# Expert phase of a hybrid decoder step: block results stored from ScalarE's queue instead of GpSimd's

**Trace summary.** How to read it: one execution, slowest core, us unless ns; L and a number is a source line. 1 busy time by engine, 2 the same in 40 slices (tenths; PEclk the granted TensorE clock), 3 DMA queues, 4 the chain that set the end, 5 groups by cost and what they waited for, 6 DMA issues and landing times. The chain is left out here.

```text
span 3191.4 us, 46062 instructions
## 1 busy us (share of the span) xinstructions
PE 2709.6 (85%) x15013; PEld 1384.8 (43%) x15013; DVE 1380.4 (43%) x2512; ACT 937.2 (29%) x1751; POOL 503.0 (16%) x678
## 2 busy tenths in 40 slices
PE   7999999977888888687776999679999999899940
PEld 3444444423444444344442455335554554455520
DVE  3141413237999999333321777612221221122237
ACT  2313030216888888222221122110100000001014
POOL 0101010100000000133332122211111111111136
PEclk9999999988999999899997999889999999999975
DMA  7020101066131510599996343378796669968637
GB/s 296 13 79 23 70 27 40 27 259 202 50 124 63 160 40 1 185 351 349 333 345 190 137 148 126 119 236 271 244 313 200 207 205 338 359 217 277 230 107 252
DMA packets 275565, 575.30 MB, mean 180 GB/s; under 512 B 59210, under 2 KB 75659, under 8 KB 271168
## 3 DMA queue, kind: packets, MB, share of 16 engines
q1 hardware_dynamic: 192620, 427.99, 38.6%
q0 software_dynamic: 82480, 145.43, 14.1%
q10 hardware_dynamic: 324, 0.10, 0.0%
HBM read 460.86 MB, written 112.29 MB: 180 GB/s over the span
## 5 line engine op out<-in xcount | busy, mean ns | idle before, releaser
L1930 PE MATMUL h<-w,xT 128*64 128x256 f32 x5120 | 590.7, 384 | 15.4 <-DMA w<-in_w 14.1
L1930 PEld LDWEIGHTS h<-w,xT 128*64 128x64 f32 x5120 | 363.9, 138 | 239.1 <-issue 70.6
L968 DVE TENSOR_TENSOR_SCAN left<-leave,left 128x512 f32<-128x512 f32 (+3 forms) x320 | 356.7, 1115 | 30.6 <-ACT leave L931 30.5
L418 PE MATMUL bank<-xnT,w_in 128*128 128x512 f32 x768 | 330.3, 592 | 0.0
L1943 PE MATMUL yb<-w,hT 128*64 128x512 f32 x1280 | 310.2, 606 | 0.0
L1010 PE MATMUL tb<-ident,w 128*128 128x128 f32 x1088 | 178.4, 288 | 88.1 <-DVE w L959 86.2
L1911 ACT ACTIVATE sg<-h 128x128 f32<-128x128 f32 x160 | 44.4, 278 | 687.0 <-PE h L1930 687.0
L1590 PE MATMUL pb<-w_out,featT 128*128 128x512 f32 x512 | 229.4, 601 | 2.3 <-DVE t L1655 2.3
L418 PEld LDWEIGHTS bank<-xnT,w_in 128*128 128x128 f32 x768 | 145.6, 190 | 181.8 <-issue 180.3
L931 ACT ACTIVATE leave<-zb,nbiasP 128x512 f32<-128x512 f32 (+3 forms) x320 | 208.4, 651 | 40.8 <-DVE w L959 27.6
L418 PE MATMUL bank<-w_in,xnT 128*128 128x512 f32 x512 | 220.4, 592 | 0.0
(11 more groups left out here) (366 smaller groups left out, 2886.9 us busy)
## 6 DMA issues: line engine op xcount, KB each, us to landing
w<-in_w SPq DMA_DIRECT2D x96, 2048.0 KB, 20.3
vp<-in_cache_v POOLq DMA_DIRECT2D x256, 256.0 KB, 5.1
w<-in_cache_k SPq DMA_DIRECT2D x256, 256.0 KB, 4.8
ys_d<-zeros SPq DMA_DIRECT2D x32, 816.0 KB
slab<-in_w_ada SPq DMA_DIRECT2D x24, 1024.0 KB, 18.3
ys_d<-y POOLq DMA_DIRECT2D x83, 256.0 KB, 10.0
x_in<-xs_d POOLq DMA_DIRECT2D x162, 128.0 KB, 6.2
w_in<-in_w_in SPq DMA_DIRECT2D x5, 2048.0 KB, 20.3
```

Source lines behind the costliest of these rows:

```text
L418: mm = pe.matmul(ps[:, :], w, m, start=(i == 0), stop=(i == len(parts) - 1))
L968: dve.tensor_tensor_scan(left[n % 4][:, at:at + cols][:, ::-1], leave[n % 4][:, 0:cols][:, ::-1], leave[n % 4][:, 0:cols][:, ::-1], left[n ...
L1930: mm = pe.matmul(h[half][q * G:q * G + G, 0:2 * P], xT[:, c % (XW // P), c // (XW // P) * G:c // (XW // P) * G + G], w13[i][:, c, :, cols] ...
```

**Old kernel.**

| what | value |
|---|---|
| median of 3 runs | 3194.71 us (3189.9 to 3195.67) |
| profiled execution | 3192.91 us, its span 3191.4 us |
| stretch 2400 to 2600 us: TensorE busy, granted clock, DMA share | 195.59 us, 0.99, 0.66 |
| stretch 2600 to 2800 us: the same | 182.58 us, 0.97, 0.92 |
| period of a block without a DMA wait (first sigmoid at 2652.16, next at 2663.78) | 11.62 us |
| ys_d<-y, GpSimd queue, 83 stores of 256 KB | 10.0 us to landing, median; longest 15.5 |
| x_in<-xs_d, GpSimd queue, 162 loads of 128 KB | 6.2 us to landing, median; longest 14.0 |
| GpSimd waiting at a store for the store before | 426.4 us in 67 waits |
| TensorE waiting for weights in the expert phase | 14.1 us in 2 waits, longest 9.7 |

**Task.**

```python
def expert_block(args):
    toks, e = args
    xb = x_pad[toks]
    hb = jax.nn.silu(xb @ w1[e]) * (xb @ w3[e])
    return hb @ w2[e]

out = lax.map(expert_block, (row_tok.reshape(n_blocks, EXPERT_BLOCK), block_expert))
out = out.reshape(n_rows, d) * row_gate[:, None].astype(x.dtype)
return jax.ops.segment_sum(out, row_tok, num_segments=n_tok + 1)[:n_tok]
```

**Patch.** GpSimd keeps only the row loads. ScalarE issues the store of block n-1 between the two sigmoids of block n, from its own queue, with the same two conditions as before (result copied to y, previous store landed). The first store of zeros, which waits for VectorE's memset, moves with it, so that GpSimd's first row load has nothing ahead of it. In the kernel before, GpSimd stored block n-2 after loading block n; the store of block n-1 goes to the same rows as before. The stores of zeros go from three to two.

```diff
             @block.gpsimd
             def _(pool):
-                pool.nop().then_inc(s["ye"], 2)
                 pool.nop().then_inc(s["xT"], 1)
-                pool.wait_ge(s["go"], 1)
-                pool.dma_start(strips(io["ys_d"], 0), y[:, 0, :]).then_inc(s["st"], 16)
+
                 def load(n, row):
                     hold(pool, s["xT"], n + 1, s["sp"])
                     for half in range(2):
                         pool.dma_start(x_in[64 * half:64 * half + 64, :], strips(io[f"xs_d{half}"], row)).then_inc(s["in"], 16)
 
-                def store(n):
-
-                    hold(pool, s["ye"], n + 1, s["sp"])
-                    hold(pool, s["st"], 16 * n + 16, s["sp"])
-                    pool.dma_start(strips(io["ys_d"], n * G + G), y[:, ds(n & 1, 1), :].rearrange("p a n -> p (a n)")).then_inc(s["st"], 16)
...
                 def body(n, e, b, offs):
                     load(n, pool.snap(e * CAP + offs + b * G))
-                    store(n)
 
                 n = experts(pool, body, before)
                 load(n, 0)
-                store(n)
-                store(n + 1)
-                hold(pool, s["st"], 16 * n + 48, s["sp"])
                 hold(pool, s["in"], 32 * n + 32, s["sp"])
 
             @block.scalar
...
+                def store(n):
+
+                    hold(act, s["ye"], n + 1, s["sp"])
+                    hold(act, s["st"], 16 * n + 16, s["sp"])
+                    act.dma_start(strips(io["ys_d"], n * G + 2 * G), y[:, ds((n + 1) & 1, 1), :].rearrange("p a n -> p (a n)")).then_inc(s["st"], 16)
 
                 def body(n, e, b, extra):
                     for half in range(2):
                         act.wait_ge(s["h"], 2 * n + half + 1)
                         act.activation(sg[:, half, :], h[half][:, 0:P], ACT.Sigmoid).then_inc(s["sg"], 1)
+                        if half == 0:
+                            store(n)
                     turned(n + 1)
 
+                act.nop().then_inc(s["ye"], 1)
+                act.wait_ge(s["go"], 1)
+                act.dma_start(strips(io["ys_d"], 0), y[:, 0, :]).then_inc(s["st"], 16)
                 turned(0)
-                experts(act, body)
+                n = experts(act, body)
+                store(n)
+                hold(act, s["st"], 16 * n + 32, s["sp"])
...
-                    dve.wait_ge(s["st"], 16 * n + 32)
+                    dve.wait_ge(s["st"], 16 * n + 16)
```

**Forecast.** The prediction took TensorE to bound the expert phase, with only waits for transfers to be won. Its terms, -18 - 6 - 4 + 5 = -23 us, gave 3172 us, with a range from 3148 to 3200 us.

**Effect.** The kernel now needs 4.0% more time.

The changed kernel took 3319.64 us (median of 4 runs, 3315.86 to 3326.84) against 3195.19 us for the kernel before, timed beside it: a ratio of 1.0397, 95% interval [1.0375, 1.0418]. It is slower by about 124 us. The profiled execution's span is 3317.3 us against 3191.4.

A forecast was written before the change was run, and what follows sets the result against it.

The forecast's parts named there:

- the row loads land sooner: Expert phase: with stores on another queue, row loads land several microseconds sooner, removing about 18 of 23.4 us of TensorE's waits.
- the start gains 4 us: Start of the expert phase: without the store of zeros ahead and the memset wait, first rows land about 4 us sooner.
- 6 us of slower matmuls: TensorE in the expert phase: some 6 us of slower matmuls behind the longer waits for rows go.
- an occasional late store and some waits for weights cost 5 us: Shared DMA engines: part of the wait for rows returns as wait for weights, and a store is occasionally late; 5 us lost.
- The rival that was named: ScalarE between sigmoids: issue and predecessor wait overrun by 0.7 us in 80 blocks, 56 us lost, about 3222 us; slower 0.14.

**Why the prediction was wrong.**

The forecast was 3172 us, within 3148 to 3200, with faster as the likely case; measured were 3319.64 us against 3195.19. The main cause: ScalarE works in order, and the store that it now issues between its two sigmoids stands behind a wait for the store before it. Beside the weight loads that store had its last packet 15.0 to 20.0 us after its issue in 38 of 81 cases, and the place between the sigmoids allows about 14.2. In 39 of 80 blocks the second sigmoid is late, by 3.8 us on average; TensorE stands 123.4 us for the product that needs it and works 36.6 us longer for the same matmuls, as its clock was at the lower level for 109.2 us of the phase instead of 20.5. With the wait for the predecessor taken out and all else kept, 104 of the 124 us came back (3215.39 us). With the same wait but only a quarter of the weights from the fourth expert on, 3 sigmoids were late and the kernel took 3168.3 us.

Point by point:

- That the row loads land sooner and about 18 of the 23.4 us of waits for rows within the phase go. Right, and a little more: all 23.4 us went, and the median landing fell from 6.2 to 4.9 us.
- That the start gains 4 us, because the first row load waits neither behind the store of zeros nor for VectorE's memset. The sign was right, the size not, and of the two reasons only the second held. The load was issued 1.46 us earlier after the memset's start, but its rows were used 7.3 us after the issue with the store of zeros on the other queue, and 7.0 us after it with the store ahead on their own. The first transposes gained 1.15 us and the first matmuls of h 2.4 us, counted from the memset.
- That 6 us of slower matmuls behind the waits for rows go. The effect is real, and it turned round: the new stops brought 36.6 us of slower matmuls. Behind a stop of 3.33 us eight matmuls took 3.29 us instead of 1.94, at a mean granted clock of 0.58, and over the stretch from 2800 to 3000 us the clock was 0.95 instead of 1.00. The Trainium skill, "TensorE: Matmul & The Clock Gate", section "HAM oscillation — how this bites in real kernels", describes the same: a wait for a transfer in each pass of a loop lets the clock fall, and the price is paid again behind every wait. The trace agrees in kind, with 24 falls of the clock beside 39 stops; here TensorE waits for a sigmoid that a transfer holds up. What it costs is taken from the trace.
- That stores and weights share the DMA engines, and an occasional late store and some waits for weights cost 5 us. This step failed. Late was not an occasional store but nearly every second one, and its cost was not 5 us but 123.4 us of stops and 36.6 us of slower matmuls; the waits for weights even fell, by 4.9 us. The prediction set no landing time against the 14.2 us that the new place allows. The table of the kernel before had part of it: a longest landing of 15.5 us, and 67 waits of a store for its predecessor. There those waits lay on GpSimd, which had the time for them. What the table could not show is that stores from ScalarE's queue would land later still, up to 20.0 us.
- The rival that was named, ScalarE standing in order behind a wait for the predecessor that overruns the gap between the sigmoids, is what happened. It was priced as 0.7 us in each of 80 blocks, 56 us against 28 won, which gave 3222 us; it was 3.8 us in 39 blocks, with slower matmuls on top. With 0.14 for slower its chance was far too small.

Two rivals were tested. The issue of a DMA from ScalarE between the sigmoids makes none of them late: with stores of an eighth of the data, in the same place and behind the same waits, the kernel took 3154.63 us and no sigmoid was late. The choice of queue doesn't make the lateness, though it seems to add to it: with the stores on GpSimd's queue and ScalarE made to wait for them in front of the first sigmoid, 40 blocks were late, by 1.7 us each, and the kernel took 3212.39 us. On GpSimd's queue no store took more than 15.5 us to land, in that run or in the kernel before. What is not settled is how the difference from 1.7 to 3.8 us divides between the queue and the place, which are not quite alike, and why, with the predecessor's wait gone, TensorE waited 35 us more for weights than in the changed kernel. In that run the median landing of a weight load was 27.0 us, against 20.5 in the kernel before, so full stores on ScalarE's queue and weight loads seem to hold each other up; at 3215.39 us it was still 0.7% above the kernel before, and freeing ScalarE from the wait alone did not win the move back.

The Trainium skill, "DMA: Bandwidth & Descriptors", section "Anatomy of one DMA — SWDGE (gpsimd) path", says that DMA engines don't wait on semaphores and that the wait happens on the issuing sequencer before dispatch. The traces agree: in the changed kernel the issue rows of ScalarE stand 18.2 us apart across a late block, and the sigmoid behind them is held with them.

**What to carry to other kernels.**

A transfer brings its waits to the engine that issues it. Before a store with a wait moves to an engine that the critical chain runs through, set the longest landing under the heaviest traffic, not the median, against the period that the new place allows; where landings can overrun it, an idle engine is the right issuer, or the wait has to go first. An idle engine works in order too: with GpSimd made to store only after the running block's first sigmoid, its next row load stood behind that wait, TensorE waited for rows in every block and the kernel took 3960.0 us. The landing has to be known for the queue that will carry the store: 15.5 us at most from GpSimd's here, up to 20.0 us from ScalarE's. A wait that costs nothing on an idle engine says nothing about its price elsewhere. The same wait can also be free on a busy one, if TensorE would have stood for another transfer in that block: with the stores left on GpSimd's queue and only the wait added between ScalarE's sigmoids, the kernel took 3196.34 us.

**What the hardware showed that I had not expected.**

- The store's packets are served far from evenly. In the changed kernel a store issued at 2652.43 us moved its first packet at 2657.57. In the 4 us from 2656 to 2660 us its queue and that of the weights moved (packets, MB, share of 16 engines):

```profile
q1 hardware_dynamic: 767, 1.55, 100.4%
q10 hardware_dynamic: 28, 0.06, 3.7%
```

- While SyncE is issuing weights (2648.91 to 2654.43), a store issued at 2652.43 has moved 3 packets by 2658; one issued at 2692.31, with no weights beside it, moved its first packet 1.2 us after the issue and 46 of its 130 within 4 us. The Trainium skill, "DMA: Bandwidth & Descriptors", section "Queues, rings and completion order", says that the rows of SyncE and ScalarE have no DMA engines and no descriptor generator of their own. That ScalarE's store waits for the generator behind SyncE's weights would fit, but no run here separates it from the engines' own backlog.
- The end of a store hangs on a few late packets: from 2669 to 2670.5 us all queues together moved 0.10 MB, a mean of 67 GB/s, the last four of the store's 130 packets were among it, and ScalarE was still waiting. Free bandwidth on the mean doesn't make a store land.
